# One-column norm sums, an earlier PSUM copy and other filler weights in the DeltaNet stage of a two-block kernel

## What was changed

Three edits in this stage. `token_sums` multiplies with one column of ones and writes one column of PSUM for each result, all in bank 0, and `norm_roots` reads them there. `keeps_by` lets `keep` stand where the second product of its pair ends before the next dependent step (`then`), in the six groups too, where it had to end before the filler at hand (`name`). In the last two groups the filler weight of `p0` is 7 in place of 10; the total for a group stays the same, so the other slots take up the difference.

```diff
@@ -1994,7 +1994,7 @@
         for i in range(NG):
             total = 128 if i < 4 else 96
-            inner = [("a", 4), ("b", 20), ("p0", 7 if i < 4 else 10)]
+            inner = [("a", 4), ("b", 20), ("p0", 7)]
             for l in range(1, LEV):
                 inner += [(f"p{l}", 3), (f"y{l}", 2)]
@@ -2032,8 +2032,7 @@
         def keeps_by(name, then):
 
-            soon = begins(name if name[0] == "g" else then)
-            return sum(unit(q, 2) <= soon or unit(q, 4) < begins(then) for q in range(NQ))
+            return sum(unit(q, 2) <= begins(then) or unit(q, 4) < begins(then) for q in range(NQ))
@@ -2296,8 +2295,8 @@
                             for m in range(MT):
                                 for e in range(per):
-                                    last = nc.tensor.matmul(spread_of[:, g, m * P:(m + 1) * P],
-                                                            sqj[:, g * per + e, m * P:(m + 1) * P], ones[:, :],
+                                    last = nc.tensor.matmul(PS[:, 0, g * MT + m:g * MT + m + 1],
+                                                            sqj[:, g * per + e, m * P:(m + 1) * P], ones[:, 0:1],
                                                             start=(e == 0), stop=(e == per - 1))
                         last.then_inc(summed, 1)
@@ -2578,8 +2577,7 @@
                             act.wait_ge(normed, (8, 16, 17, 18)[n - 1])
-                            nc.scalar.activation(per_token[:, 0:MT * w].unsqueeze(2),
-                                                 PS[:, 0:w // 2, :].rearrange("p b (t n) -> p (b t) n", n=P)[:, :, 0:1], ACT.Sqrt, bias=eps_c[:, :],
+                            nc.scalar.activation(per_token[:, 0:MT * w], PS[:, 0, 0:MT * w], ACT.Sqrt, bias=eps_c[:, :],
                                                  scale=scale).then_inc(roots, 1)
```

## The program it belongs to

```python
def l2_norm(x):
    xf = x.astype(jnp.float32)
    return (xf * lax.rsqrt(jnp.sum(xf * xf, axis=-1, keepdims=True) + EPS)).astype(x.dtype)

def deltanet_branch(p, conv_w, a_log, dt_bias, out_g):
    ...
    qkv = jax.nn.silu(causal_depthwise_conv(p[..., :c_qkv], conv_w))
    ...
    q = jnp.repeat(l2_norm(q), rep, axis=2) * DN_HEAD_DIM ** -0.5
    k = jnp.repeat(l2_norm(k), rep, axis=2)
    ...
    o = gated_delta_rule(...)
    o = rms_norm(o.astype(p.dtype), out_g)

def second_block(...):
    ...
        xq = proj[..., -(XA_WIDTH + INNER):-INNER]
        z = proj[..., -INNER:]
        xa = memory_cross_attention(xq, mem_n, mem_w_kv[i], xa_q_norm_g[i], xa_k_norm_g[i])
        y = jnp.concatenate([mix, xa], axis=-1) * jax.nn.silu(z)
        x = x + jnp.einsum("bse,ed->bsd", y, w_out[i])
```

## Baseline

| | |
|---|---|
| median of 3 runs | 3731.56 us (3728.32 to 3734.58) |
| profiled execution: its time | 3734.58 us |
| profiled execution: span of the trace | 3732.9 us |
| TensorE matmul busy | 3603.4 us, 97% |
| TensorE weight load busy | 3181.4 us, 85% |
| VectorE busy | 2060.9 us, 55% |
| ScalarE busy | 620.7 us, 17% |
| GpSimd busy | 913.2 us, 24% |

### Its profile

The page is one execution under the profiler, slowest core; times in us unless marked ns, Lnnn a source line. Parts: engine busy times, 40 slices in busy tenths (PEclk is TensorE's granted clock), DMA queues, the critical chain, the costliest instruction groups (busy, mean ns, idle before and its releaser), DMA issues. The chain is left out here.

```text
span 3732.9 us, 51127 instructions
## 1 busy us (share of the span) xinstructions
PE 3603.4 (97%) x20754; PEld 3181.4 (85%) x20754; DVE 2060.9 (55%) x4109; ACT 620.7 (17%) x1423; POOL 913.2 (24%) x813
## 2 busy tenths in 40 slices
PE   8999999999999999998777999999899999999999
PEld 6878887899998888887666777777799999999988
DVE  4882102145540498855678644444456766677653
ACT  0002112100002112221245300000222122222100
POOL 0000100101000154445766544444200021222100
PEclk9999999999999999999988999999999999999999
DMA  5433432344543799998898599999533422222353
GB/s 213 147 132 139 147 124 80 113 158 179 220 189 138 262 319 387 377 389 308 278 299 288 212 333 331 340 343 334 215 136 128 167 94 92 92 91 90 122 206 113
DMA packets 159015, 776.66 MB, mean 208 GB/s; under 512 B 19477, under 2 KB 21421, under 8 KB 122813
## 3 DMA queue, kind: packets, MB, share of 16 engines
q1 hardware_dynamic: 100536, 518.52, 38.1%
q0 software_dynamic: 57344, 251.69, 18.7%
q10 hardware_dynamic: 900, 3.17, 0.3%
HBM read 762.67 MB, written 10.64 MB: 207 GB/s over the span
## 5 line engine op out<-in xcount | busy, mean ns | idle before, releaser
L405 PE MATMUL PS<-mem,ring 128*128 128x272 f32 (+1 forms) x2816 | 649.0, 393 | 3.0 <-DMA ring<-in_first_tiles 3.0
L405 PEld LDWEIGHTS PS<-mem,ring 128*128 128x128 f32 x2816 | 542.8, 193 | 107.8 <-issue 5.3
L1272 POOL DMA_INDIRECT mem<-in_peer_ug,idx x256 | 303.1, 1184 | 659.2 <-DVE idx L1786 347.1
L1924 DVE SCALAR_TENSOR_TENSOR mem<-mem 128x768 f32<-128x768 f32 x256 | 261.2, 1020 | 289.6 <-DMA mem<-in_peer_vg,idx 282.7
L1839 DVE CUSTOM_DVE_ANT_0 mem<-mem 128x1152 f32<-128x1152 f32 x256 | 348.6, 1364 | 129.9 <-DMA mem<-in_peer_ug,idx 119.7
L1386 PE MATMUL PS<-mem 128*128 128x256 f32 x1792 | 387.2, 379 | 0.0
L1386 PEld LDWEIGHTS PS<-mem 128*128 128x128 f32 x1792 | 340.3, 190 | 46.6 <-DMA mem<-in_peer_ud 0.5
L413 PEld LDWEIGHTS PS<-mem,ring 128*128 128x128 f32 x3136 | 350.3, 192 | 0.1
L413 PE MATMUL PS<-mem,ring 128*128 128x128 f32 x3136 | 350.3, 275 | 0.0
L1298 POOL DMA_INDIRECT mem<-in_peer_vg,idx x256 | 273.2, 1067 | 284.2 <-DVE mem L1924 227.6
L2270 PE MATMUL PS<-mem,ring 128*128 128x128 f32 x2560 | 312.3, 275 | 0.9 <-issue 0.6
(11 more groups left out here) (413 smaller groups left out, 4386.1 us busy)
## 6 DMA issues: line engine op xcount, KB each, us to landing
ring<-in_first_tiles SPq DMA_DIRECT2D x144, 1024.0 KB, 4.8
ring<-in_dn_tiles SPq DMA_DIRECT2D x88, 1024.0 KB, 5.0
mem<-in_peer_vd SPq DMA_DIRECT2D x128, 640.0 KB, 7.0
mem<-in_peer_ud SPq DMA_DIRECT2D x128, 448.0 KB
ring<-in_out_panels SPq DMA_DIRECT2D x16, 2048.0 KB, 9.4
ring<-in_w_out SPq DMA_DIRECT2D x8, 2048.0 KB, 10.1
ring<-in_peer_wq SPq DMA_DIRECT2D x8, 2048.0 KB, 9.8
mem<-second_keys SPq DMA_DIRECT2D x64, 256.0 KB
```

The lines of the kernel that those rows point to most:

```text
L405: last = nc.tensor.matmul(PS[:, 4 + n % 4, 0:T if wide else TX], wslots[slot_of[n]][:, k, :], x, start=(k == 0), stop=(k == KT - 1))
L1272: nc.gpsimd.indirect_dma_start(Ug[:, at % US, :], None, a["peer_ug"], bass.IndirectOffsetOnAxis(ap=idx[:, n, j:j + 1], axis=0)).then_inc(u ...
L1924: nc.vector.scalar_tensor_tensor(hc, Vg[:, at % GS, :], dots[:, m, h * PTOP + j:h * PTOP + j + 1], hc, ALU.mult, ALU.add).then_inc(vg_used, 1)
```

## Forecast, written ahead of the run

The prediction took TensorE to bound the kernel where the change acts, so only its own time or a new wait counts. It summed 3731.6 + 1.4 (filler) + 0.5 (earlier keeps) = 3733.5 us, range 3728 to 3741.

## Measured

New time over old: 1.0105, so slower.

The changed kernel takes 3768.79 us (median of 4, 3757.61 to 3776.88) against 3729.94 us before (median of 4, 3722.28 to 3734.58); the ratio is 1.0105, 95% interval [1.0087, 1.0124]. It is slower by about 39 us.

A forecast was written before the change was run, and what follows sets the result against it.

The forecast's parts named there:

- about +0.5 us: In some DeltaNet slots, earlier keeps put a copy and the previous pair's SiLU ahead of ScalarE's level copies: about +0.5 us.
- The way to slower: A SiLU pulled forward waits for convolution, holding TensorE's level copy: about 0.5 us on some 20 pairs, 3743 us; slower 18%.
- One-column sums gain nothing: 64 norm-sum matmuls, 128 instructions: loading 128x128 weights sets the pace, so one column gains about 0, not 6 us.
- The filler weights: Last two groups: 1.2 us less filler each becomes GpSimd wait, +2.4 us; VectorE waits shorten perhaps 1 us; net +1.4 us.

The follow-up runs named there:

- the run with mixed widths: Kernel before with norm sums of 1, 64, 1 and 32 columns, results at their old place; one execution, 3723.12 us beside 3722.24 before.

## Looking back

### Why the prediction was wrong

It forecast no measurable change, 3733.5 us with a range up to 3741, and the kernel took 3768.79 us. The main cause of the loss is the SiLU that the earlier PSUM copy takes along. ScalarE runs its work in program order, as both traces show. With the copy placed earlier in the six groups, the SiLU of the pair before it came ahead of the two copies of an inversion level in groups 0 to 3. It waits 5.7 us for VectorE's convolution; TensorE needs the level copies and stands 4 us; behind that its granted clock is 0.50 for some 10 us. With this edit alone the kernel took 3751.53 us against 3725.39, and the stage 35.1 us more, of 44.8 for the whole change. With the copy as early and the SiLU at its old place the kernel took 3725.6 us against 3725.39, and the stage was as long as before. The whole change with each SiLU at its old place took 3735.89 us against 3722.24, with 14.8 us more in the stage.

- **The step that failed: "about +0.5 us" for the earlier copies.** The prediction said that they could give nothing, since TensorE waited only 0.3 us for them, and that is right: the 0.3 us are there afterwards too. It then put the work that they set ahead of the level copies at about 0.5 us in all, which has room for a little busy time, 0.38 us for a copy and 0.63 us for a SiLU, and for no wait. The cost was the wait in front of the SiLU. That wait stood in the trace before, 3.83 us for the convolution, harmless as it came behind the level copies; ScalarE's 17% busy share did not show it. The size is 4.3 us of wait and 4.4 us of lower clock in a group, 35.1 us in four, where 0.5 us had been put down.
- **The way to slower had the mechanism but not the price.** It named a SiLU held by the convolution in front of the level copy, and gave it about 0.5 us on each of some 20 pairs, 3743 us. It was four places at 8.7 us. Asking at which places VectorE finishes the convolution after TensorE's product would have found them: in group 0, in the trace before, the product is done at 2990.2 us and the convolution at 2994.6.
- **The clock was no term of the sum at all.** Every stretch of the stage before showed a granted clock of 1.00, and the prediction had no term for a fall. Of the 8.7 us in a group half is the clock. The Trainium skill, "TensorE: Matmul & The Clock Gate", section "What's actually happening", says that the array's clock has two levels, 1.2 and 2.4 GHz, that the lower is the default, and that activity releases it to the higher. By that page a new wait has a second cost behind it; the trace agrees, with 25 instructions in 5 us after the wait against 48.
- **One-column sums gain nothing: right in the pace, wrong in the sum.** The prediction said that weight loads set the pace, 112 ns whether 128 or 64 columns move. One column took 109 ns. The section "LDWEIGHTS (loading the stationary operand)" of the same page of the Trainium skill puts the time of a load by its columns alone; its formula gives an estimate of 107 ns for 128. The pace of 109 to 112 ns in these traces agrees within 5 ns, though one load by itself lasts 192 ns there. But the sums alone made the stage 8.0 us longer (kernel ratio 1.0018, interval [1.0003, 1.0033]), as the clock fell at them though TensorE was busy without a gap. The term was 0 and should have been +5 to +8 us.
- **The filler weights: +1.4 us was forecast, +3.0 us found** in the stage, with no difference in the kernel's time that could be measured. The wait for GpSimd grew by 1.3 us, less than the 2.4 us set down: the filler in front of it shrank by 8 instructions in each group, from 34 to 26 (0.9 us, not 1.2), and the wait behind it grew from 0.2 to 0.9 us. The wait for VectorE grew by 1.7 us, where the prediction had it shrink by 1 us. With all three edits and the SiLU at its old place the part of the stage from the first group on was 6.7 us longer, through one wait of 2.75 us in the last group, where one GpSimd mask lasted 3.45 us instead of 1.58, and a lower clock behind it. Why was not tested.

The three edits alone make 35.1 + 8.0 + 3.0 = 46.1 us of stage, against 44.8 us together. So they nearly add up, but in part by two differences that cancel. The clock fell at four sums in the run with the sums alone and at two in the trace of the whole change, so that these cost 8.1 and 4.8 us; the groups took 35.1 and 3.0 us more in the single edits and 40.0 in the whole change, and the last group, with its longer mask and the slower products behind it, was 2.2 us longer there than with the filler alone. In the kernel's time the three edits alone make 26.1 + 4.8 + 0.5 = 31.4 us against 38.9, where the interval of the first alone spans 21 us.

### What to carry to other kernels

Before work is moved up in an in-order engine, look at what it waits for and what comes along with it, not at how long it runs: here a SiLU of 0.63 us cost 35 us because a 5.7 us wait moved with it ahead of what TensorE needed. Where TensorE runs at full clock throughout, count the slower stretch behind a new wait as well: here waits of about 4 us cost 4.4 us more behind them, one of 2.75 us cost 1.6 us more in one trace and 3.0 in another. Narrowing the moving side of float32 matmuls whose pace the weight loads set saved almost nothing here, 109 ns against 112, and it cost the clock.

### What the runs showed of the hardware that was not expected

- The granted clock falls without any idle time. At 32 back-to-back instructions with one moving column and 128x128 weights, about 3.5 us of work, it fell to its lower level in all four places of two runs, in two of four of the whole change, and in one of two of the run with mixed widths; once at such a sum with 32 columns; and neither at the one sum with 64 columns nor at the 64-column products of the six groups. Four of these twelve falls began before the sum was over: it took 4.2 to 4.4 us in place of 3.6.
- It also fell behind a wait well under 4 us: behind 2.75 us of idle time in group 5, 16 instructions took 3.5 to 3.8 us instead of 1.95. Behind waits of 1.3 us they took the usual 2.0 us.
- The same GpSimd mask lasted 1.58 us beside a VectorE instruction of 1.75 us, and 3.45 us beside one of 0.69 us.
